# Three heads' queries ahead of the expert stream, the other ten query blocks inside it

**Profiler page.** The page is one execution under the profiler, slowest core; times in us unless marked ns, Lnnn a source line. Parts: engine busy times, 40 slices in busy tenths (PEclk is TensorE's granted clock), DMA queues, the critical chain, the costliest instruction groups (busy, mean ns, idle before and its releaser), DMA issues. The chain is left out here.

```text
span 3443.8 us, 35908 instructions
## 1 busy us (share of the span) xinstructions
PE 2370.1 (69%) x12916; PEld 1206.5 (35%) x12916; DVE 2002.3 (58%) x4963; ACT 902.2 (26%) x2078; POOL 1356.3 (39%) x911
## 2 busy tenths in 40 slices
PE   4998999879555565555556555389997755555555
PEld 2676467677211111111111111157577731111111
DVE  2344622362677787778778775334423567778775
ACT  1213542313222222222222221122443222222221
POOL 1213033413444444444444443123145454444442
PEclk7999999989877777777776767689899887777777
DMA  6512012311999999999999999473124289999997
GB/s 249 223 49 98 1 47 89 135 39 63 413 421 421 421 421 421 421 421 421 421 420 404 422 421 397 162 287 110 37 76 166 97 341 421 421 421 421 421 421 298
DMA packets 140341, 977.97 MB, mean 284 GB/s; under 512 B 18048, under 2 KB 19106, under 8 KB 23684
## 3 DMA queue, kind: packets, MB, share of 16 engines
q0 software_dynamic: 110592, 805.36, 56.4%
q1 hardware_dynamic: 26496, 165.03, 13.0%
q10 hardware_dynamic: 3076, 5.30, 0.4%
HBM read 974.48 MB, written 1.15 MB: 283 GB/s over the span
## 5 line engine op out<-in xcount | busy, mean ns | idle before, releaser
L1622 PE MATMUL ps<-arena 64*64 64x512 f32 x6144 | 1106.5, 855 | 836.6 <-ACT arena L1376 835.5
L1322 POOL DMA_INDIRECT arena<-in_peer_rows,arena x768 | 899.7, 1171 | 1012.8 <-PE ps L1622 911.9
L1518 DVE SCALAR_TENSOR_TENSOR arena<-arena 128x1024 f32<-128x1024 f32 x768 | 934.9, 1224 | 397.3 <-DMA arena<-in_peer_rows,arena 395.7
L1622 PEld LDWEIGHTS ps<-arena 64*64 64x64 f32 x6144 | 257.3, 175 | 1683.2 <-ACT arena L1376 1378.0
L595 POOL TENSOR_TENSOR mixer_w_low<-arena,mixer_w_high 128x2048 fp32r<-128x2048 f32 x66 | 308.7, 4678 | 512.3 <-ACT mixer_w_high L616 512.3
L1403 ACT ACTIVATE arena<-arena 128x2 f32<-128x2 f32 x384 | 78.1, 203 | 977.4 <-DVE arena L1518 976.9
L1376 ACT ACTIVATE arena<-ident,arena 128x64 f32<-128x64 f32 x768 | 225.4, 340 | 408.3 <-DVE arena L1543 407.2
L340 PE MATMUL ps<-mixer_h_high,mixer_w_high 128*128 128x512 f32 (+1 forms) x704 | 155.1, 365 | 30.6 <-PEq L163 20.7
L616 ACT ACTIVATE mixer_w_high<-arena 128x2048 fp32r<-128x2048 f32 x66 | 125.9, 1907 | 90.7 <-PEq L958 90.7
L340 PE MATMUL ps<-mixer_h_low,mixer_w_high 128*128 128x512 f32 (+1 forms) x704 | 142.7, 346 | 0.0
L340 PEld LDWEIGHTS ps<-mixer_h_high,mixer_w_high 128*128 128x128 f32 x704 | 116.4, 198 | 71.2 <-issue 55.0
(11 more groups left out here) (226 smaller groups left out, 3084.3 us busy)
## 6 DMA issues: line engine op xcount, KB each, us to landing
arena<-in_w_in SPq DMA_DIRECT2D x54, 1024.0 KB, 4.8
arena<-in_w_ada SPq DMA_DIRECT2D x48, 1024.0 KB, 8.1
arena<-in_peer_w_q SPq DMA_DIRECT2D x16, 1024.0 KB, 4.8
arena<-in_peer_rows,arena POOLq DMA_INDIRECT x768, 22.8
arena<-in_w_out SPq DMA_DIRECT2D x8, 1024.0 KB, 4.8
arena<-mod SPq DMA_DIRECT2D x12, 512.0 KB, 7.3
arena<-in_na_bias SPq DMA_DIRECT2D x2, 2048.0 KB, 9.6
arena<-in_w_br_a SPq DMA_DIRECT2D x4, 1024.0 KB, 4.8
```

The source lines that it names most:

```text
L1322: pool.indirect_dma_start(out=rows[buf_of(n)], out_offset=None, in_=table, in_offset=bass.IndirectOffsetOnAxis(ap=idx[:, t % 2, s:s + 1], ...
L1518: dve.scalar_tensor_tensor(out=rows[b][:, 0:D], in0=rows[b][:, 0:D], scalar=1.0, in1=h2[:, t, :], op0=ALU.mult, op1=ALU.mult, accum_out=ac ...
L1622: ins = pe.matmul(acc(t)[side, bank, :], diag[own, n % ND, :], rows[b][own, D + half * 512:D + (half + 1) * 512], start=n % SLOTS == 0, st ...
```

**Old kernel.**

| what | before |
|---|---|
| median of 3 runs | 3440.24 us |
| the profiled execution: time, span | 3445.66 us, 3443.8 us |
| TensorE busy, mean granted clock | 2370.1 us (69%), 0.823 |
| VectorE, ScalarE, GpSimd busy | 2002.3, 902.2, 1356.3 us |
| gathers of expert rows | 768, 805.36 MB, 56.4% of the DMA engines' span |

**Computes.**

```python
def peer(h, w_q, sub_keys, u_tab, v_tab):
    B, L, D = h.shape                       # D = 1024, PEER_HEADS = 8, K = 16
    n = B * L
    K = PEER_TOPK
    hf = h.reshape(n, D)
    q = (hf @ w_q).reshape(n, PEER_HEADS, 2, PEER_DKEY // 2)
    s = jnp.einsum('nhpd,pkd->nhpk', q, sub_keys).astype(jnp.float32)
    s_top, i_top = lax.top_k(s, K)
    cand = s_top[:, :, 0, :, None] + s_top[:, :, 1, None, :]
    cand_idx = i_top[:, :, 0, :, None] * PEER_NKEYS + i_top[:, :, 1, None, :]
    best, pos = lax.top_k(cand.reshape(n, PEER_HEADS, K * K), K)
    idx = jnp.take_along_axis(cand_idx.reshape(n, PEER_HEADS, K * K), pos, axis=-1)
    g = softmax_f32(best).astype(h.dtype)
    ...
        u = jnp.take(u_tab, ic, axis=0)
        a = jax.nn.gelu(jnp.einsum('cd,chkd->chk', hc, u), approximate=False)
        v = jnp.take(v_tab, ic, axis=0)
        return jnp.einsum('chk,chkd->cd', a * gc, v)
```

**Patch.**

`FIRST_HEADS = 3`: blocks 0 to 5 and their scores stay ahead of the stream. Blocks 6 to 15 stand in TensorE's program in front of slots 1, 4, 7, ..., 28, and a head's scores two slots after its second block. ScalarE takes a block out of PSUM, and makes a later block's high part, ahead of the gelu of a slot pair. GpSimd makes the low parts of blocks 6 and 7 ahead of the first gather and the others between gathers. Gathers 0 to 35 go round six buffers; gather 36 waits for the last block, and from it on all twelve are used.

```diff
+    N_EARLY = 36
     def buf_of(n):
-        return n % NR
+        return n % NE if n < N_EARLY else (n - N_EARLY + NE) % NR
...
+    FIRST_HEADS = 3
+    C0 = 2 * FIRST_HEADS
+    BLOCK_EVERY = 3
+    def block_at(c):
+        return BLOCK_EVERY * (c - C0) + 1
+    def scores_at(h):
+        return block_at(2 * h + 1) + 2
...  GpSimd
-            for c in range(2, HP):
+            for c in range(2, C0):
                 block_low(c)
             for n in range(N_SLOTS):
+                if n == 0:
+                    block_low(C0)
+                    block_low(C0 + 1)
+                for c in range(C0 + 2, HP):
+                    if n == block_at(c - 2) + NE + 2:
+                        block_low(c)
                 if n % TOPK == 0:
                     pool.wait_ge(idx_ready, n // TOPK + 1)
-                if n == NE:
+                if n == N_EARLY:
                     pool.wait_ge(q_ps, HP)
...  ScalarE
-            for c in range(HP):
+            for c in range(C0):
                 query_out(c)
-                if c + 2 < HP:
-                    high(c + 2)
+                high(c + 2)
                 if c % 2 and c >= 3:
                     for t in range(NQT):
                         scores_out(c // 2 - 1, t)
             for t in range(NQT):
-                scores_out(PEER_H - 1, t)
+                scores_out(FIRST_HEADS - 1, t)
+            def routing(n):
+                for c in range(C0, HP):
+                    if n == block_at(c) + 1:
+                        query_out(c)
+                        if c + 2 < HP:
+                            high(c + 2)
+                for h in range(FIRST_HEADS, PEER_H):
+                    if n == scores_at(h) + 1:
+                        for t in range(NQT):
+                            scores_out(h, t)
...
             for g in range(NQT * GROUPS):
+                routing(GS * g - 1)
+                routing(GS * g)
...  TensorE
-            for h in range(PEER_H):
+            for h in range(FIRST_HEADS):
                 query(2 * h)
                 query(2 * h + 1)
                 if h >= 1:
                     scores(h - 1)
-            scores(PEER_H - 1)
+            scores(FIRST_HEADS - 1)
+            def routing(n):
+                for c in range(C0, HP):
+                    if n == block_at(c):
+                        query(c)
+                for h in range(FIRST_HEADS, PEER_H):
+                    if n == scores_at(h):
+                        scores(h)
...
             for n in range(N_SLOTS):
                 t = n // SLOTS
+                routing(n)
```

**Outcome.** The edit hardly moved the run time (-0.44%).

The kernel after takes 3426.39 us (median of 6 runs, 3420.60 to 3429.39), the kernel before, run beside it, 3440.78 us (6 runs, 3437.83 to 3444.67). The ratio is 0.9956, 95% interval 0.9943 to 0.9968: 14.4 us or 0.44% faster. The profiled execution took 3426.12 us; its span is 3424.3 us.

The account below looks back on a forecast made before the run. The prediction took the stream to be bound by its gathers, with idle DMA ahead of it to save: layer 0 gains 9 us, layer 1 loses 4, the clock adds 5, 10 net, so 3430 us, between 3408 and 3451 (8 in 10).

Parts of the forecast that it names:

- The stream is bound by the gathers, and nothing of that shrinks: Gather stream: DMA share 1.01 at 421 GB/s, 2.49 us a slot; only idle DMA ahead of it can shrink.
- Head start 56 and 22 us: Ahead of the stream: first gather leaves some 56 us sooner in layer 0 and 22 in layer 1, 78 in all.
- VectorE's choice of experts: Start of layer 1's stream: choosing the first experts holds the first gather back to about 2749 us.
- 23 and 19 us for two blocks and six slots: Stream with blocks: six slots take 23 us in layer 0 and 19 in layer 1, against 14.9 by DMA.
- block, copy, gelu, diagonal and slot come one after the other, and six buffers hide nothing: Stream with blocks: ScalarE waits for a block before the next gelu; six buffers allow no more run-ahead to hide it.
- layer 0's net: Layer 0: last block ends near 933, plus 4 us landing, against about 946 before for 34 gathers: gains 9 us.
- 5 us for a higher clock: TensorE in the stream: being busier, it is granted a somewhat higher clock, which adds perhaps 5 us of gain.
- Layer 1 loses 4 us: Layer 1: last block ends near 2858, 34 gathers before through at about 2858; 4 us landing makes a 4 us loss.

**Why the prediction came out in direction and size, and where it was off.**

The prediction was 3430 us; the change took 3426.39, against 3440.78 before. The main cause is a head start that is only partly given back, and only in layer 0 is the rest worth anything. There the first gather leaves 57.2 us sooner after the stage's start (110.7 to 53.6 us), and the stream from first to last gather is 39.0 us longer (1279.0 to 1318.0): 18.2 us gained. In layer 1 a start 22.0 us sooner meets 23.7 given back. With the change in layer 0 alone the kernel took 3424.60 us, as fast as the whole.

- **"The stream is bound by the gathers, and nothing of that shrinks"**: right. After the last block the DMA share is 1.01 at 421 GB/s in both kernels, with TensorE's clock at 0.64 in a stretch of after and 0.78 in the same stretch of before.
- **Head start 56 and 22 us**: right, 57.2 and 22.0. That VectorE's choice of experts, not the low part of block 7, holds layer 1 back also held: the first gather waited 3.46 us for it.
- **23 and 19 us for two blocks and six slots**: right, a little low. From block 6 to block 14 TensorE took 94.2 us in layer 0 (four rounds of 23.6) and 79.5 in layer 1 (19.9).
- **What slows it: block, copy, gelu, diagonal and slot come one after the other, and six buffers hide nothing**: right, and each part has now a price. With only a third of each block's matmuls the kernel took 3406.84 us (20 less). With the blocks, but not the scores, copied out of PSUM after the diagonals it took 3414.07 us (12 less), so the order on ScalarE was worth 12 us by itself. Six buffers with no block among the slots made the kernel before 16 us slower, 3456.31 us; five in place of six made the change 12 us slower, 3438.38 us. These prices overlap and are not to be added: in the loop each wait hides behind another.
- **The step that was off is the size of layer 0's net, put at 9 us and measured at 18.** It was the difference of two times, the last block's end near 933 us plus 4 us for the last gather to land, against 946 us for the same 34 gathers before. The first was too late: the block ended at 929.9 in a stage that began 3.9 us later than before's, so 7 us sooner than expected, 5 of them because slot 0 was weighted at 818.5 (814.6 on the clock of before) and not at 820. The 4 us were 5: the 34th dot product stands at 934.98. The second was too early: before, that dot product stands at 954.08. Of these 8 us, 5 cancel, as they are 2 MB of vectors at 421 GB/s, which both kernels load once the last block is done. The other 3 count; from 858 to 870 us, where the first gathers leave, the DMA share was 0.76. So 7 less 1 and 3 more make the missing 9. At the 37th gather, where both have paid for the vectors, the dot products stand at 961.60 and 948.13: 13.5 us ahead in spite of the later stage, 17.4 in all.
- **5 us for a higher clock**: not seen. The clock was higher, 0.95 with blocks among the slots against 0.78 in the stream, but the rounds, put at 23 and 19 us without this term, took 23.6 and 19.9, so it brought nothing beyond them. The sum 9 less 4 plus 5 came to 10 us, near the 14.4 measured, partly by luck: this term stood in for part of what was missing in layer 0.
- **Layer 1 loses 4 us**: 1.7 by the gathers, and no run separates so little from 0. That it gains nothing held.

The Trainium skill, "PSUM — Partial Sum Buffer", section "Engine vs sequencer instructions", says that the queues of ScalarE, VectorE and GpSimd are strict FIFO. The traces agree: while ScalarE waited 47.1 us for ten blocks, VectorE, its dot products done, waited 41.1 us for the gelus behind them, and moving the copy behind the diagonals cut it to 14.0.

**What to carry to other kernels.**

Work that stands ahead of a DMA-bound stream can be fed into it, but it is worth only the head start less what the stream loses while the work is inside: here 57 less 39 us in the layer with large blocks, 22 less 24 in the one with small blocks. Compare the time of one round (here 23.6 us) with the DMA time of its slots (14.9) before moving anything. Put a copy that waits for the inserted work behind, not ahead of, the short steps that free the stream's buffers, but keep ahead of them any copy that the producer itself waits for: the first was worth 12 us, and breaking the second cost 30 (3444.18 us with the copies of blocks and scores both moved behind the diagonals, 3414.07 with those of the blocks alone). Buffers lost to make room have a price of their own, so measure them without the inserted work.

**What the runs showed of the hardware that was not expected.**

**GpSimd's low parts stall VectorE.** Ahead of the stream VectorE is mostly idle and nobody notices; inside it they meet. Two views of the kernel after, VectorE and then GpSimd, in layer 1:

```profile
2751.68 0.43 DVE L1486 MAX8 bv_p<-arena 128x8 f32<-128x256 f32 x1
2752.14 2.35 DVE L1571 TENSOR_TENSOR arena<-arena 128x2 f32<-128x2 f32 x1
```

```profile
2752.04 2.41 POOL L1306 TENSOR_TENSOR w_low_p<-arena,w_high_p 128x1024 fp32r<-128x1024 f32 x1
```

A product of two columns took 2.35 us, as long as GpSimd's subtraction that began 0.1 us earlier; the median of the 384 such products is 0.16 us. Between 820 and 932 us five of these took 1.17 to 2.34 us, 9.4 us together, and a dot product, which also reads two operands, took 3.28 in place of 1.22. Between 2740 and 2836 four two-operand steps took 11.0 us together. In the stream of before there are none. The gelu weights, and so the diagonals, stand behind them. The Trainium skill, "SBUF — State Buffer", section "SBUF: two separate sides", says that VectorE and GpSimd share one port pair under an exclusive lock held for the whole instruction, also against a VectorE operation with two SBUF inputs; the trace agrees. What the stalls cost the kernel was not measured by a run of its own.

**A pause costs TensorE twice.** While it waited 11.77 us for slot 0 the granted clock was 0.50, 1.2 GHz, from 810 to 820 us, and block 6's first third then took 3.49 us where later ones took 2.11. In layer 1 short pauses do it too:

```profile
2781.60 1.98 PE L1659 MATMUL ps<-arena 64*64 64x512 f32 x8 [4.16 <-ACT arena L1402]
2783.51 2.07 PE L1618 MATMUL ps<-h_high_p,w_high_p 128*128 128x256 f32 x8
...
2791.74 1.22 PE L1618 MATMUL ps<-h_high_p,w_high_p 128*128 128x256 f32 x8
```

After a wait of 4.16 us the slot and the third of a block behind it ran slowly, 2.07 us for the third; after one of 1.07 us it took 1.22. The Trainium skill, "TensorE: Matmul & The Clock Gate", section "What's actually happening", says of the clock that "the default state is throttled, and activity releases the throttle"; the rows agree. It is also a part of why leaving out two thirds of each block, 36 us of matmuls in layer 0, brought only 15 us there: TensorE was less busy, and its clock fell from 0.95 to 0.88. By an estimate from the rows, its 70.47 us of busy time would have been about 65 at 0.95, so the clock took 5 of the missing 21; the share of each other limit was not measured.
